# A hybrid decoder layer on one core: the mixer's weights split once, kept as parts in DRAM and loaded as parts from then on

## The chip, the core and the metric

The kernel runs on one core of a Trainium2 chip. The metric is the device time of one launch in microseconds (us), taken as the median of the runs. Names used below: PE is the matmul engine, ACT the scalar engine, DVE the vector engine, POOL the gpsimd engine, SP the engine that only issues DMAs here. POOL issues DMAs too, on a queue of its own (q0 in the profile; SP's is q1).

## What is computed

One decoder layer in float32: a mixer of three head groups (gated linear attention, a short gated convolution, cross-attention into 256 memory tokens), a layer norm, a feed-forward part and a second layer norm. What matters here is that every projection multiplies the 2048 x 1024 activations by weights that are the same for all tokens:

```
z = h @ w_in                                   # 1024 x 2576, gives q, k, v, g, a_low, conv and xq columns
...                                            # GLA, short conv, cross-attention
mix = concatenate([y_gla, y_conv, y_xa]) @ w_out        # 1024 x 1024
x = layer_norm(alpha * x + mix)
ff = square(relu(x @ w_ff1)) @ w_ff2
out = layer_norm(alpha * x + ff)
```

## The kernel before

A float32 product is made of three matmuls of rounded parts: each operand is split into a high part (the value rounded to the matmul's fp32r format) and a low part (value minus high part), and `three` sums low x high, high x low and high x high.

The mixer goes over the 2048 tokens in four blocks of 512 (t = 0 to 3). A block uses 28 weight tiles of 128 x 1024 floats (512 KB), called slots 0 to 27: slots 0 to 3 and 8 to 11 are tiles of w_out (they make the output of the block before), slots 4 to 7 and 12 to 27 are tiles of w_in; 16 to 19 (`J_V`) make the values v. A slot is used by 24 matmuls with 512 columns. After block 3 eight more slots (t = 4, 0 to 7) make the last block's output. In block 0 slots 0 to 3 hold the memory's key and value weights and there are no output tiles.

Each use of a slot takes three steps. SP loads the tile into one of two buffers `raw`. ACT writes the high part into `w_hi[slot % 4]`, once the slot four places earlier, which had that place of the ring, has been multiplied. DVE writes the low part into `w_lo[slot % 4]`. PE waits for the low part by `lo_done`. All engines' orders are written out by hand in `mixer_block`; `next_split(t, j)` in ACT's and DVE's orders splits the slot four places after j. So every tile is loaded and split four times in a launch, once per block.

In block 0, around the values, the orders are these. PE multiplies slots 16 to 19 by row pieces, then goes in rounds c = 0 to 3: `score(c)`, three quarters of a column tile from slot 20 on, `attend(c)`. `attend(c)` needs the probabilities that DVE's `mask_scores(c)` makes from the scores, the rows of v that ACT copies out (`v_rows`), and the bank `ob` that ACT empties by `copy_o`. DVE's order there is `mask_scores(0)`, split of slot 22, `update_state(0)`, `mask_scores(1)`, split of slot 23. ACT's order is split of slots 20 and 21, copy of the first v rows, split of slot 22, the other three copies, split of slot 23, `copy_o`. POOL waits there until the second of the four v row tiles is done (`main_done` 14), then issues the loads of the next block's four row tiles of x (512 KB each).

The feed-forward part that follows the mixer uses the same ring and the same split for its own weights.

Of the kernel before, what the change touches and what calls it, by code (L numbers as in the profile page):

```python
# [51 lines left out]
AUX_LOW, AUX_GATE, AUX_GLA, AUX_PAIR, AUX_USES = 0, 1, 3, 7, 17  # L52
ACT_STEPS_FIRST, ACT_STEPS = 12, 24
# [21 lines left out]
def hybrid_layer(nc, x, mem, w_in, w_gate_up, b_gate, conv_w, gla_norm_g, w_mem_kv, w_out,  # L75
# [34 lines left out]
    with ExitStack() as ctx:  # L110
# [132 lines left out]
        raw_landed = [sem(f"raw_landed{i}") for i in range(RAW)]  # L243
        hi_done, lo_done, row_used = sem("hi_done"), sem("lo_done"), sem("row_used")
# [11 lines left out]
        first_landed = [sem(f"first_landed{i}") for i in range(4)]  # L256
# [24 lines left out]
        ff.first_slot = 28 * NBLK + 4  # L281
        ff.h_dram = nc.dram_tensor("h_dram", (2, 7, 16, P, 512), F32, kind="Internal").ap()
# [23 lines left out]

        def raw_turn(t, j):
            if isinstance(t, int) and t == 0 and j < 8:
                return j // RAW if j < RAW else j // RAW - 1
            return (4 // RAW) * (7 * t - 1) + j // RAW - 1  # L310
# [25 lines left out]
        @block.sync  # L336
        def _(sp):
            def load(t, j, source):
                if slot_n(t, j) in (4, 5):
                    sp.wait_ge(lo_done, slot_n(t, j) - 3)  # L340
                else:
                    sp.wait_ge(lo_done, slot_n(t, j) - RAW + 1)
# [28 lines left out]
            for i in range(4):  # L371
                load(NBLK, i, slot_source(J_OUT_A + i))
            for i in range(4):
                load(NBLK, 4 + i, slot_source(J_OUT_B + i))
            sp.wait_ge(lo_done, ff.first_slot - 1)
# [10 lines left out]
        def _(pool):  # L386
# [83 lines left out]
        def _(pe):  # L470
            three = three_products(pe)

            def transposes(u_sc, j):
# [8 lines left out]
            def column_quarter(t, j, q):  # L482

                if q == 0:
                    pe.wait_ge(lo_done, slot_n(t, j) + 1)
# [13 lines left out]
            def row_piece(t, j0, i, c, a_hi, a_lo, kt0):  # L499

                j = j0 + i
                if c == 0:
                    pe.wait_ge(lo_done, slot_n(t, j) + 1)
# [279 lines left out]
        def reuse(eng, t, j):  # L783

            if isinstance(t, int) and t == 0 and j < 16:
                if 4 <= j < 8:
                    eng.wait_ge(main_done, j - 3 if j < 6 else 4)
                elif j >= 12:
                    eng.wait_ge(main_done, slot_n(0, j - 8) + 1)
                return  # L790
            p = j - 4
            group = {0: 0, 8: 1, 16: 2}.get(p - p % 4)
            if isinstance(t, int) and t == NBLK and p >= 4:
                group = 1
            if p < 0 or group is None or p % 4 == 3:
                eng.wait_ge(main_done, slot_n(t, p) + 1)
            else:
                eng.wait_ge(row_used, 9 * t - 6 + 3 * group + p % 4 + 1)


        @block.scalar
        def _(act):
# [10 lines left out]
            def next_split(t, j):  # L813

                split(*following(t, j))
# [280 lines left out]
            split(NBLK, 4)  # L1096
# [3 lines left out]
            split(NBLK, 5)  # L1100
# [4 lines left out]
            split(NBLK, 6)  # L1105
# [5 lines left out]
            split(NBLK, 7)  # L1111
# [20 lines left out]
        def _(dve):  # L1132
            def split(t, j):

                dve.wait_ge(hi_done, slot_n(t, j) + 1)
# [4 lines left out]
            def next_split(t, j):  # L1140
                split(*following(t, j))
# [368 lines left out]
            split(NBLK, 4)  # L1510
# [3 lines left out]
            split(NBLK, 5)  # L1514
# [8 lines left out]
            split(NBLK, 6)  # L1523
# [5 lines left out]
            split(NBLK, 7)  # L1529
# [244 lines left out]
def slot_low(dve, ff, m):  # L1774
# [3 lines left out]
    dve.wait_ge(ff.hi_done, ff.first_slot + m + 1)  # L1778
# [5 lines left out]
def feed_forward(nc, block, ff, w1_v, w2_rows, normed, out_rows, ln1_g, ln1_b, ln2_g, ln2_b, HALF, NT):  # L1784
# [9 lines left out]
    FIRST = ff.first_slot  # L1794
# [49 lines left out]
    def _(sp):  # L1844
# [4 lines left out]
        def load(hf, p, k):  # L1849

            s = KF * place(hf, p) + k
            if s < 4:
                sp.wait_ge(lo_done, FIRST + EXPAND_SLOTS - 2 + max(s - 1, 0))
            else:
                sp.wait_ge(lo_done, FIRST + EXPAND_SLOTS + s - 3)
# [13 lines left out]
        for chunk in range(CHUNKS):  # L1869
# [5 lines left out]
            if chunk + 1 < CHUNKS:  # L1875
                sp.wait_ge(lo_done, FIRST + PRODUCTS * chunk + 5)
                for b in range(2):
                    sp.dma_start(w1_block(ff.w_raw[b]), w1_source(w1_v, chunk + 1, b)).then_inc(ff.w1_landed[b], 16)
                for b in range(2, 4):
                    sp.wait_ge(lo_done, FIRST + PRODUCTS * chunk + 4 + b)  # L1880
# [113 lines left out]
    def _(pe):  # L1994
        three = three_products(pe)

        def expand(chunk):

            a, b = pairs[chunk % 2], pairs[1 - chunk % 2]
            for o in range(PRODUCTS):  # L2000
# [3 lines left out]
                pe.wait_ge(lo_done, n + 1)  # L2004
# [34 lines left out]
        def contract(hf, p):  # L2039
# [9 lines left out]
            for k in range(KF):  # L2049
# [4 lines left out]
                pe.wait_ge(lo_done, FIRST + EXPAND_SLOTS + KF * place(hf, p) + k + 1)  # L2054
# [8 lines left out]
        for hf in range(2):  # L2063
            for p in SEQUENCE[hf]:
                contract(hf, p)
                if hf == 1 and p == 4:
                    for k in range(KF - BY_TILE, KF):
                        pe.wait_ge(lo_done, FIRST + EXPAND_SLOTS + KF * place(hf, p) + k + 1)
# [7 lines left out]
        for t in range(4):  # L2076
            for k in range(KF - TAIL_K, KF):
                if t == 0:
                    pe.wait_ge(lo_done, FIRST + EXPAND_SLOTS + CONTRACT_SLOTS + KF * 6 + k + 1)
# [337 lines left out]
```

## Time and profile before

| | us |
|---|---|
| median of 3 runs (2059.72 to 2060.63) | 2059.97 |
| the profiled execution, own time | 2059.97 |
| its span from first to last instruction | 2058.2 |
| PE busy in the span | 2042.5 |
| DVE busy | 1424.0 |
| ACT busy | 976.8 |

The time is 1.8 us more than the span. PE's busy time is the union of its matmuls, whose ends are modelled: a 512-column matmul shows 0.39 us, but the next one starts before it ends. The rate of PE is therefore read from the distance of starts.

### The profile page before, as it was taken

The numbers are of one execution on the slowest core, as the hardware profiler recorded it, in microseconds if no ns is written. First come the engines' busy times: TensorE is split into PE (matmuls) and PEld (weight loads), VectorE is DVE, ScalarE is ACT, GpSimd is POOL, SyncE is SP. The second block draws the span as 40 slices with busy tenths as digits, with TensorE's granted clock in tenths as the row PEclk, the third lists the DMA queues.
The fourth block names the chain that finished last, engine by engine and source line by source line (L and its number), as shares of the span: only waits on it lengthen the run. The fifth ranks groups of instructions, "written<-read, shape, count | busy, mean of one in ns | idle before, by whom it ended". The sixth has DMA issues, their size and how long they took to land. (4 is left out here: it accounts for less than half of the span.)

```text
span 2058.2 us, 29111 instructions
## 1 busy us (share of the span) xinstructions
PE 2042.5 (99%) x11424; PEld 1679.4 (82%) x11424; DVE 1424.0 (69%) x2131; ACT 976.8 (47%) x1323; POOL 223.6 (11%) x391
## 2 busy tenths in 40 slices
PE   9999999999999999999999999999999999999998
PEld 8778788778777878888888888888888888888887
DVE  6687668756866688766757776766656668766477
ACT  5454544455445447655546544545433334433333
POOL 3000000000000003245301121111100000000000
PEclk9999999999999999999999999999999999999999
DMA  6143252425142525367566787776977657756664
GB/s 188 53 122 116 70 167 60 134 62 170 57 123 62 175 68 168 126 227 217 190 225 209 251 315 265 271 279 236 339 245 267 194 193 230 241 195 194 193 219 162
DMA packets 244329, 374.36 MB, mean 182 GB/s; under 512 B 18032, under 2 KB 119504, under 8 KB 244192
## 3 DMA queue, kind: packets, MB, share of 16 engines
q1 hardware_dynamic: 213536, 275.82, 41.4%
q0 software_dynamic: 30656, 96.67, 13.9%
q8 instruction: 91, 1.49, 0.3%
q14 instruction: 46, 0.38, 0.1%
HBM read 272.81 MB, written 99.61 MB: 181 GB/s over the span
## 5 line engine op out<-in xcount | busy, mean ns | idle before, releaser
L1781 DVE TENSOR_TENSOR w_lo<-w_b,w_hi 128x1024 fp32r<-128x1024 f32 x142 | 173.6, 1224 | 154.3 <-ACT w_hi L1748 154.0
L1748 ACT ACTIVATE w_hi<-raw 128x1024 fp32r<-128x1024 f32 x142 | 150.1, 1059 | 232.3 <-PE main L71 98.3
L1781 DVE TENSOR_TENSOR w_lo<-raw,w_hi 128x1024 fp32r<-128x1024 f32 x142 | 173.7, 1224 | 111.4 <-ACT w_hi L1748 111.2
L1748 ACT ACTIVATE w_hi<-w_b 128x1024 fp32r<-128x1024 f32 x142 | 150.0, 1057 | 157.5 <-PE aux L71 79.7
L69 PE MATMUL main<-xT_lo,w_hi 128*128 128x512 f32 x512 | 210.4, 411 | 0.0
L71 PE MATMUL main<-xT_hi,w_hi 128*128 128x512 f32 x512 | 200.1, 391 | 0.0
L70 PE MATMUL main<-xT_hi,w_lo 128*128 128x512 f32 x512 | 199.7, 390 | 0.0
L1137 DVE TENSOR_TENSOR w_lo<-raw,w_hi 128x1024 fp32r<-128x1024 f32 x114 | 138.8, 1221 | 70.9 <-ACT w_hi L811 69.2
L69 PE MATMUL main<-x_lo,w_hi 128*128 128x512 f32 x448 | 174.3, 389 | 0.2 <-ACT z L2092 0.2
L69 PE MATMUL sc<-x_lo,w_hi 128*128 128x512 f32 x448 | 174.3, 389 | 0.2 <-ACT z L2092 0.2
L70 PE MATMUL sc<-x_hi,w_lo 128*128 128x512 f32 x448 | 174.3, 389 | 0.0
L70 PE MATMUL main<-x_hi,w_lo 128*128 128x512 f32 x448 | 174.3, 389 | 0.0
L71 PE MATMUL sc<-x_hi,w_hi 128*128 128x512 f32 x448 | 174.3, 389 | 0.0
L71 PE MATMUL main<-x_hi,w_hi 128*128 128x512 f32 x448 | 174.3, 389 | 0.0
L811 ACT ACTIVATE w_hi<-raw 128x1024 fp32r<-128x1024 f32 x114 | 120.2, 1056 | 73.9 <-DMA raw<-in_w_in_dram 29.3
L69 PE MATMUL main<-w_lo,w_hi 128*128 128x512 f32 x384 | 149.4, 389 | 0.0
L70 PE MATMUL main<-w_hi,w_lo 128*128 128x512 f32 x384 | 149.4, 389 | 0.0
L71 PE MATMUL main<-w_hi 128*128 128x512 f32 x384 | 149.4, 389 | 0.0
L69 PEld LDWEIGHTS main<-xT_lo,w_hi 128*128 128x128 f32 x512 | 96.1, 188 | 24.2 <-issue 4.8
L70 PEld LDWEIGHTS main<-xT_hi,w_lo 128*128 128x128 f32 x512 | 96.3, 188 | 21.2 <-issue 2.9
L71 PEld LDWEIGHTS main<-xT_hi,w_hi 128*128 128x128 f32 x512 | 96.1, 188 | 21.1
L69 PE MATMUL main<-w_lo,y_hi 128*128 128x512 f32 (+1 forms) x272 | 108.5, 399 | 0.0
(306 smaller groups left out, 4499.4 us busy)
## 6 DMA issues: line engine op xcount, KB each, us to landing
raw<-in_w_in_dram SPq DMA_DIRECT2D x80, 512.0 KB, 3.9
h_dram<-z SPq DMA_DIRECT2D x64, 512.0 KB, 4.0
raw<-h_dram SPq DMA_DIRECT2D x112, 256.0 KB, 2.7
w_b<-h_dram SPq DMA_DIRECT2D x112, 256.0 KB, 2.8
h_dram<-h_s SPq DMA_DIRECT2D x48, 512.0 KB, 4.0
raw<-in_w_out_dram SPq DMA_DIRECT2D x32, 512.0 KB, 3.5
raw<-in_w_ff_dram SPq DMA_DIRECT2D x32, 512.0 KB, 6.2
w_b<-in_w_ff_dram SPq DMA_DIRECT2D x32, 512.0 KB, 6.2
```

What stands on the lines that cost most here:

```text
L69: pe.matmul(dst, a_hi, b_lo, start=first, stop=False, skip_group_check=onto)
L70: pe.matmul(dst, a_lo, b_hi, start=False, stop=False, skip_group_check=onto)
L71: return pe.matmul(dst, a_hi, b_hi, start=False, stop=last, skip_group_check=onto)
L811: act.activation(w_hi[:, j % RING, :], raw[:, j % RAW, :], ACT.Copy).then_inc(hi_done, 1)
L1137: dve.tensor_tensor(w_lo[:, j % RING, :], src, w_hi[:, j % RING, :].bitcast(F32), ALU.subtract).then_inc(lo_done, 1)
L1748: act.activation(hi, slot_tile(ff, m), ACT.Copy).then_inc(ff.hi_done, 1)
L1781: dve.tensor_tensor(lo, slot_tile(ff, m), hi.bitcast(F32), ALU.subtract).then_inc(ff.lo_done, 1)
```

## The change

The split of a tile is made once. In block 0 for slots 18 to 27 and in block 1 for slots 0 to 17, POOL stores both parts of the tile to DRAM (`parts_dram`) after DVE has written the low part. The ten late slots of block 1, all slots of blocks 2 and 3 and the eight slots after block 3 are no longer loaded raw and split; SP loads their two parts straight into `w_hi` and `w_lo`. Where a slot's place in the ring was stored from, the next writer of that place waits for the store (`saved`). SP now does the wait for the place that ACT did (`reuse`). 116 splits in the mixer become 42; the feed-forward part's counts are shifted accordingly. Of the eight slots after block 3 the loads of the last four now stand behind the first two loads of feed-forward weights.

```
+SAVED_LATE = 18
...
+        parts_dram = nc.dram_tensor("parts_dram", (28, 2, P, 1024), F32, kind="Internal").ap()
...
-            eng.wait_ge(lo_done, 28 * NBLK)
+            eng.wait_ge(lo_done, ff.first_split)
...
+        for t, j in slots:
+            saved_n[t, j] = stores[j % RING]
+            if t == 0 or t == 1 and j < SAVED_LATE:
+                split_n[t, j] = len(split_n)
+                stores[j % RING] += 1 if (t == 0) == (j >= SAVED_LATE) else 0
+            else:
+                loads[j % RING] += 1
+                loaded_n[t, j] = loads[j % RING]
...
+        def reuse(eng, t, j):
...
+                elif j >= 12:
+                    eng.wait_ge(main_done, slot_n(0, j - 8) + 1)
+                    eng.wait_ge(saved[j % RING], 32 * saved_n[t, j])
+                return
+            eng.wait_ge(saved[j % RING], 32 * saved_n[t, j])
...
+            def load_parts(t, j):
+                reuse(sp, t, j)
+                for i in range(2):
+                    sp.dma_start((w_hi, w_lo)[i][:, j % RING, :].bitcast(F32), parts_dram[weights_of(t, j), i, :, :]
+                                 ).then_inc(loaded[j % RING], 16)
+
             for t in range(1, NBLK):
                 for j in range(28):
-                    load(t, j, slot_source(j))
...
+                    if (t, j) in split_n:
+                        load(t, j, slot_source(j))
+                    else:
+                        load_parts(t, j)
+            for j in range(4):
+                load_parts(NBLK, j)
+            sp.wait_ge(lo_done, ff.first_split)
             sp.dma_start(w1_block(ff.w_raw[0]), w1_source(w1_v, 0, 0)).then_inc(ff.w1_landed[0], 16)
-            sp.wait_ge(lo_done, ff.first_slot)
             sp.dma_start(w1_block(ff.w_raw[1]), w1_source(w1_v, 0, 1)).then_inc(ff.w1_landed[1], 16)
+            for j in range(4, 8):
+                load_parts(NBLK, j)
...
+            def store_parts(t, j):
+                pool.wait_ge(lo_done, split_n[t, j] + 1)
+                for i in range(2):
+                    pool.dma_start(parts_dram[weights_of(t, j), i, :, :], (w_hi, w_lo)[i][:, j % RING, :].bitcast(F32)
+                                   ).then_inc(saved[j % RING], 16)
+
             pool.wait_ge(main_done, 14)
             for j in range(4):
                 transposed(0, j)
                 load_rows(1, j, x_landed)
+            for j in range(SAVED_LATE, 28):
+                store_parts(0, j)
             def mixer_block(t, next_t, landed):
                 for j in range(4):
+                    if t == 1:
+                        store_parts(1, j)
                     transposed(t, j)
                     load_rows(t - 1, j, res_landed)
+                if t == 1:
+                    for j in range(4, SAVED_LATE):
+                        store_parts(1, j)
...
+            def weights_ready(t, j):
+                if (t, j) in split_n:
+                    pe.wait_ge(lo_done, split_n[t, j] + 1)
+                else:
+                    pe.wait_ge(loaded[j % RING], 16 + 32 * loaded_n[t, j])
...
             def next_split(t, j):
 
-                split(*following(t, j))
+                if following(t, j) in split_n:
+                    split(*following(t, j))
...
-            split(NBLK, 4)
             x_evacuate(act, ff, 0)
```

What this does to the engines' orders is seen at three places. The first is POOL's order from the last constants of block 0 on. Before (L425 loads rows of x, L434 stores normed rows):

```order
L421 DMA g_col<-in_ln_g_dram 128x8x1
L421 DMA b_col<-in_ln_b_dram 128x8x1
L425 DMA rows<-in_x_dram 128x1024 [waits sc_done1,main_done,sc_done0]
L425 DMA rows<-in_x_dram 128x1024 [waits sc_done0,sc_done1] x7
L434 DMA normed_dram<-rows 128x1024 [waits ln_out] x4
```

Now (L475 loads rows of x, L489 stores parts; the first pair of L489 is slot 18, the next slot 19):

```order
L471 DMA g_col<-in_ln_g_dram 128x8x1
L471 DMA b_col<-in_ln_b_dram 128x8x1
L475 DMA rows<-in_x_dram 128x1024 [waits sc_done1,main_done,sc_done0]
L475 DMA rows<-in_x_dram 128x1024 [waits sc_done0,sc_done1] x3
L489 DMA parts_dram<-w_hi 128x1024 [waits lo_done]
L489 DMA parts_dram<-w_lo 128x1024
L489 DMA parts_dram<-w_hi 128x1024 [waits lo_done]
L489 DMA parts_dram<-w_lo 128x1024
```

The stores of the ten late slots of block 0 stand behind the four row loads of the next block, on the same queue, and ahead of block 1's first row load.

The second place is ACT's order in block 0 around the values. Before (L811 is the split's high part; the rows are slots 20, 21, the first copy of v, slot 22, three copies, slot 23, `copy_o`):

```order
L811 ACTIVATE w_hi<-raw 128x1024 [waits row_used,raw_landed0]
L811 ACTIVATE w_hi<-raw 128x1024 [waits row_used,raw_landed1]
L922 ACTIVATE v_rows<-main 128x512 [waits main_done]
L811 ACTIVATE w_hi<-raw 128x1024 [waits row_used,raw_landed0]
L922 ACTIVATE v_rows<-main 128x512 [waits main_done] x3
L811 ACTIVATE w_hi<-raw 128x1024 [waits main_done,raw_landed1]
L886 ACTIVATE oT<-ob 128x2x128 [waits yraw_ready,ob_done]
```

Now (L862 is the split's high part):

```order
L862 ACTIVATE w_hi<-raw 128x1024 [waits row_used,saved0,raw_landed0]
L862 ACTIVATE w_hi<-raw 128x1024 [waits row_used,saved1,raw_landed1]
L974 ACTIVATE v_rows<-main 128x512 [waits main_done]
L862 ACTIVATE w_hi<-raw 128x1024 [waits row_used,saved2,raw_landed0]
L974 ACTIVATE v_rows<-main 128x512 [waits main_done] x3
L862 ACTIVATE w_hi<-raw 128x1024 [waits main_done,saved3,raw_landed1]
L938 ACTIVATE oT<-ob 128x2x128 [waits yraw_ready,ob_done]
```

The order is the same, and each split has a wait more. For slots 20 and 21 the count waited for is zero. Slot 22 takes the place of slot 18 and waits for both its stores; slot 23 waits for those of slot 19.

The third place is SP's order in block 1 from the loads of slots 8 to 11 on. Before (L345 is the raw load):

```order
L345 DMA raw<-in_w_out_dram 128x2x512 [waits lo_done] x4
L345 DMA raw<-in_w_in_dram 128x8x128 [waits lo_done] x4
L345 DMA raw<-in_w_in_dram 128x2x512 [waits lo_done] x4
L345 DMA raw<-in_w_in_dram 128x8x128 [waits lo_done] x8
L345 DMA raw<-in_w_out_dram 128x2x512 [waits lo_done] x4
```

Now (L387 is the raw load, L413 the load of parts; the first L413 is slot 18):

```order
L387 DMA raw<-in_w_out_dram 128x2x512 [waits lo_done] x4
L387 DMA raw<-in_w_in_dram 128x8x128 [waits lo_done] x4
L387 DMA raw<-in_w_in_dram 128x2x512 [waits lo_done] x2
L413 DMA w_hi<-parts_dram 128x1024 [waits main_done,saved2]
L413 DMA w_lo<-parts_dram 128x1024
L413 DMA w_hi<-parts_dram 128x1024 [waits main_done,saved3]
L413 DMA w_lo<-parts_dram 128x1024
```

From slot 18 of block 1 on a slot has two DMAs of 512 KB instead of one, and they start only when PE is done with the ring's place, where a raw load started as soon as a raw buffer was free.

## Rows read from the trace of the kernel before

**Rows 1.** The page's head and its busy time by engine.
```profile
span 2058.2 us, 29111 instructions
PE 2042.5 (99%) x11424; PEld 1679.4 (82%) x11424; DVE 1424.0 (69%) x2131; ACT 976.8 (47%) x1323; POOL 223.6 (11%) x391
```

**Rows 2.** Waits of PE, blocks 2 and 3 (377 to 800 us): total, times, longest.
```profile
PE aux L587 <- DVE state L1232: 1.3, 4, 0.4
PE sc L608 <- DVE xp L1340: 1.3, 2, 0.6
PE ob L574 <- DVE xpT L1226: 0.5, 2, 0.3
PE sc L1652 <- DMA x_piece<-normed_dram: 0.3, 1, 0.3
```

**Rows 3.** Costliest groups of the page: the mixer's splits (busy, mean ns | idle before).
```profile
L1137 DVE TENSOR_TENSOR w_lo<-raw,w_hi 128x1024 fp32r<-128x1024 f32 x114 | 138.8, 1221 | 70.9 <-ACT w_hi L811 69.2
L811 ACT ACTIVATE w_hi<-raw 128x1024 fp32r<-128x1024 f32 x114 | 120.2, 1056 | 73.9 <-DMA raw<-in_w_in_dram 29.3
```

**Rows 4.** Timeline of POOL in block 0: start, length, idle before.
```profile
109.61 2.14 POOL L425 DMA_DIRECT2D rows<-in_x_dram  x4 [85.78 <-PE main L71]
```

**Rows 5.** First and last of those four DMAs: KB, us from issue to landing.
```profile
rows<-in_x_dram POOLq DMA_DIRECT2D x1, 512.0 KB, 4.8
...
rows<-in_x_dram POOLq DMA_DIRECT2D x1, 512.0 KB, 8.2
```

**Rows 6.** Timeline of ACT in block 0, slots 20 and 22, copies of v rows.
```profile
103.51 1.06 ACT L811 ACTIVATE w_hi<-raw 128x1024 fp32r<-128x1024 f32 x1 [3.50 <-DMA raw<-in_w_in_dram]
...
109.61 1.06 ACT L811 ACTIVATE w_hi<-raw 128x1024 fp32r<-128x1024 f32 x1 [1.33 <-DMA raw<-in_w_in_dram]
110.58 1.79 ACT L922 ACTIVATE v_rows<-main 128x512 f32<-128x512 f32 x3
```

**Rows 7.** Timeline of DVE there.
```profile
104.60 1.23 DVE L1137 TENSOR_TENSOR w_lo<-raw,w_hi 128x1024 fp32r<-128x1024 f32 x1 [4.22 <-ACT w_hi L811]
...
113.04 0.71 DVE L1232 SCALAR_TENSOR_TENSOR state<-state,decay_last,aux 64x128 f32<-64x128 f32 x2 [0.78 <-PE aux L579]
114.08 0.49 DVE L1212 TENSOR_SCALAR xpT<-ident,sc 128x128 f32<-128x128 f32 x2 [0.34 <-PE sc L558]
...
117.29 0.36 DVE L1226 COPY_PREDICATED xpT<-masks,sc 128x64 f32<-128x64 uint8 x2
```

**Rows 8.** Timeline of PE there: where `attend(1)` begins.
```profile
118.19 0.38 PE L574 MATMUL ob<-xpT,v_rows 128*128 128x128 f32 x2
```

**Rows 9.** Timeline of PE at its start: 128-column products that wait for nothing.
```profile
1.58 3.35 PE L742 MATMUL main<-ident 128*128 128x128 f32 x14 [1.58 <-POOL ident L389]
...
7.30 2.84 PE L742 MATMUL main<-ident 128*128 128x128 f32 x24
```

**Rows 10.** PE's last matmul; a later stretch (third-last column: granted clock).
```profile
2050.74 0.39 PE L71 MATMUL aux<-w_hi 128*128 128x512 f32 x1
...
2054.00:2058.00 4.00, 0.00 (x0) 0.00 (x0) 1.75 (x3) 0.00 (x0) 0.00 (x0) 0.50 0.35 131
```

**Rows 11.** Timeline of PE in block 2: one slot between two other products.
```profile
414.28 0.40 PE L644 MATMUL aux<-lowT,w_gate 96*128 96x512 f32 x1
...
419.98 0.40 PE L644 MATMUL aux<-lowT,w_gate 96*128 96x512 f32 x1
```

**Rows 12.** DMA issues of the page, then those of 297.8 to 302 us.
```profile
raw<-in_w_in_dram SPq DMA_DIRECT2D x80, 512.0 KB, 3.9
normed_dram<-rows POOLq DMA_DIRECT2D x16, 512.0 KB, 3.3
...
raw<-in_w_in_dram SPq DMA_DIRECT2D x2, 512.0 KB, 10.3
```

**Rows 13.** Busy time by stretches: us, PE (x), PEld (x), DVE (x), ACT (x).
```profile
1000.00:1100.00 100.00, 100.00 (x443) 82.81 (x442) 62.03 (x59) 52.34 (x54) 13.38 (x21) 1.00 0.56 187
2030.00:2045.00 15.00, 15.00 (x67) 12.22 (x66) 12.24 (x17) 2.98 (x6) 0.00 (x0) 1.00 0.12 46
```

More of the change, by code:

```diff
@@ L243, in hybrid_layer @@
         raw_landed = [sem(f"raw_landed{i}") for i in range(RAW)]
+        saved = [sem(f"saved{i}") for i in range(RING)]
+        loaded = [sem(f"loaded{i}") for i in range(RING)]
         hi_done, lo_done, row_used = sem("hi_done"), sem("lo_done"), sem("row_used")
@@ L255, in hybrid_layer @@
         kv_landed = [sem(f"kv_landed{i}") for i in range(2)]
-        first_landed = [sem(f"first_landed{i}") for i in range(4)]
+        first_landed = loaded
         mem_done, mem_free = sem("mem_done"), sem("mem_free")
@@ L305, in turn, with weights_of @@
             return 7 * t - 1 + j // 4
+        slots = [(0, j) for j in range(28) if not J_OUT_B <= j < J_OUT_B + 4]
+        slots += [(t, j) for t in range(1, NBLK) for j in range(28)] + [(NBLK, j) for j in range(8)]
+        split_n, saved_n, loaded_n = {}, {}, {}
+        stores, loads = [0] * RING, [0] * RING
+        for t, j in slots:
[6 more added lines that the diff above has]
+                loaded_n[t, j] = loads[j % RING]
+        assert len(split_n) == ff.first_split
         def raw_turn(t, j):
-            if isinstance(t, int) and t == 0 and j < 8:
+            if t == 0 and j < 8:
                 return j // RAW if j < RAW else j // RAW - 1
-            return (4 // RAW) * (7 * t - 1) + j // RAW - 1
+            return split_n[t, j] // RAW - 1
+        def weights_of(t, j):
+            return J_OUT_B + j - 4 if t == NBLK and j >= 4 else j
+        def reuse(eng, t, j):
+            if t == 0 and j < 16:
+                if 4 <= j < 8:
+                    eng.wait_ge(main_done, j - 3 if j < 6 else 4)
+                elif j >= 12:
[3 more added lines that the diff above has]
+            eng.wait_ge(saved[j % RING], 32 * saved_n[t, j])
+            p = j - 4
+            group = {0: 0, 8: 1, 16: 2}.get(p - p % 4)
+            if t == NBLK and p >= 4:
+                group = 1
+            if p < 0 or group is None or p % 4 == 3:
+                eng.wait_ge(main_done, slot_n(t, p) + 1)
+            else:
+                eng.wait_ge(row_used, 9 * t - 6 + 3 * group + p % 4 + 1)
         def following(t, j):
@@ L341, in load @@
                 else:
-                    sp.wait_ge(lo_done, slot_n(t, j) - RAW + 1)
+                    sp.wait_ge(lo_done, split_n[t, j] - RAW + 1)
                 shape = source.shape
@@ L484, in column_quarter @@
                 if q == 0:
-                    pe.wait_ge(lo_done, slot_n(t, j) + 1)
+                    weights_ready(t, j)
                     pe.wait_ge(main_free[j % 4], turn(t, j))
@@ L502, in row_piece @@
                 if c == 0:
-                    pe.wait_ge(lo_done, slot_n(t, j) + 1)
+                    weights_ready(t, j)
                 if i == 0:
@@ L781, in _ @@
                     x_transposes(pe, ff, X_PIECES.index(piece))
[L783 to L798, printed above, removed]
         @block.scalar
@@ L1099, in _ @@
             x_high(act, ff, 0, 1)
-            split(NBLK, 5)
             x_evacuate(act, ff, 1)
@@ L1104, in _ @@
             x_evacuate(act, ff, 2)
-            split(NBLK, 6)
             x_high(act, ff, 2, 0)
@@ L1110, in _ @@
             x_high(act, ff, 3, 1)
-            split(NBLK, 7)
             x_evacuate(act, ff, 4)
@@ L1140, in next_split @@
             def next_split(t, j):
-                split(*following(t, j))
+                if following(t, j) in split_n:
+                    split(*following(t, j))
             def tile_done(t, j):
@@ L1509, in _ @@
             steps = Steps(dve, dve_step, DVE_STEPS_FIRST + DVE_STEPS * (NBLK - 1))
-            split(NBLK, 4)
             x_sums(dve, ff, 0)
@@ L1513, in _ @@
             x_low(dve, ff, 0, 1)
-            split(NBLK, 5)
             x_sums(dve, ff, 1)
@@ L1522, in _ @@
             output_tile(NBLK, 0, 0, 1)
-            split(NBLK, 6)
             x_sums(dve, ff, 3)
@@ L1528, in _ @@
             x_low(dve, ff, 3, 1)
-            split(NBLK, 7)
             x_sums(dve, ff, 4)
@@ L1777, in slot_low @@
     hi, lo = slot_place(ff, m)
-    dve.wait_ge(ff.hi_done, ff.first_slot + m + 1)
+    dve.wait_ge(ff.hi_done, ff.first_split + m + 1)
     if LAST_HELD <= s < LAST_HELD + 4:
@@ L1852, in load @@
             if s < 4:
-                sp.wait_ge(lo_done, FIRST + EXPAND_SLOTS - 2 + max(s - 1, 0))
+                sp.wait_ge(lo_done, SPLITS + EXPAND_SLOTS - 2 + max(s - 1, 0))
             else:
-                sp.wait_ge(lo_done, FIRST + EXPAND_SLOTS + s - 3)
+                sp.wait_ge(lo_done, SPLITS + EXPAND_SLOTS + s - 3)
             dst, landed = ff.w_raw[s % 4], ff.fb_landed[s % 4]
@@ L1875, in _ @@
             if chunk + 1 < CHUNKS:
-                sp.wait_ge(lo_done, FIRST + PRODUCTS * chunk + 5)
+                sp.wait_ge(lo_done, SPLITS + PRODUCTS * chunk + 5)
                 for b in range(2):
@@ L2003, in expand @@
                 on = b if o in (1, 3, 5) else a
-                pe.wait_ge(lo_done, n + 1)
+                pe.wait_ge(lo_done, SPLITS + m + 1)
                 if m == 0:
@@ L2053, in contract @@
                     continue
-                pe.wait_ge(lo_done, FIRST + EXPAND_SLOTS + KF * place(hf, p) + k + 1)
+                pe.wait_ge(lo_done, SPLITS + EXPAND_SLOTS + KF * place(hf, p) + k + 1)
                 for t in range(4):
@@ L2067, in _ @@
                     for k in range(KF - BY_TILE, KF):
-                        pe.wait_ge(lo_done, FIRST + EXPAND_SLOTS + KF * place(hf, p) + k + 1)
+                        pe.wait_ge(lo_done, SPLITS + EXPAND_SLOTS + KF * place(hf, p) + k + 1)
                     for t in range(4):
```

15 lines of the change are left out of this document (6 added, 9 removed).

## The prediction

> **What bounds the kernel now.** I read the page's head first: PE is busy 2042.5 of 2058.2 us, DVE 69% and ACT 47% [rows 1]. So PE sets the time, and a stretch of work that leaves DVE, ACT or the DMA queues is worth only what PE waited for it. The waits of PE come next. In blocks 2 and 3, where the change takes every split away, they sum to 3.4 us [rows 2]. That is the ceiling of what the change can give back, and it has to be set against whatever new wait it makes. The third view is the timeline around the first place where a store must have landed before the ring is written again; it decides the case.
>
> **What is removed.** 74 splits go (116 become 42): 74 x 1.056 = 78 us of ACT and 74 x 1.221 = 90 us of DVE [rows 3]. PE's matmuls hide them: were that cover gone they would cost up to 90 us, but as it is they are worth only the part of the 3.4 us that stands behind a split. Of the four waits, the softmax one (0.6 us, once a block) has the split of a column tile on ACT and on DVE just ahead in the chain, so I count both, 1.3 us. The wait for `state` (four, 1.3 us) follows a run of DVE work without a split in it in its longer cases; I count one of its 0.3 us. The wait for `xpT` stands behind the convolution, not a split: nothing. The x piece (0.3 us) is issued by POOL after DVE's last low parts of the mixer, two of which go: 0.3 us. Gain 1.9 us; bounds 0 and 3.4.
>
> **What is added, and hidden.** POOL issues 28 x 2 stores. Four DMA issues take 2.14 us [rows 4], so a slot's pair takes 1.1 us and all of them 30 us of an engine that is busy 11% [rows 1]. Behind them in POOL's order stand row loads; their cover is the same as before, since each store of block 1 is ready before the transposes that the row load waits for. In blocks 2 and 3 a slot's load is 1 MB instead of 512 KB and starts only when PE has left the ring's place. PE takes 24 products a slot; 25 equal products take 414.28 to 419.98 = 5.7 us, so a slot takes 5.5 us and the load has three other slots, 16 us, to arrive [rows 11]. A 512 KB load lands 3.9 us after its issue, and 10.3 us in the worst crowd, beside POOL's burst of row loads [rows 12]. The second half of a pair follows its first by 1.25 to 1.7 us (below), so a pair needs 5 to 12 us: covered, with 4 us left in the worst stretch. If that cover went, each slot would cost what it is late.
>
> **The new wait.** Slot 22 of block 0 goes into the place of slot 18, and ACT may not write it until both stores of slot 18 have landed. Those stores can't be early: POOL first waits for the second v row tile and issues four row loads from 109.61 for 2.14 us [rows 4], so slot 18's pair is issued at 111.75 and 112.3. ACT starts slot 22's high part at 109.61 in the kernel before [rows 6]. So ACT's order stops there, with the copies of v rows 1 to 3, slot 23 and the copy out of `ob` behind it, and DVE's order stops at slot 22's low part, with `update_state(0)` and `mask_scores(1)` behind it. PE's `attend(1)` needs that mask.
>
> When does slot 18's second store land? It is the sixth of six 512 KB transfers on POOL's queue. The first row load lands 4.8 us after 109.61, at 114.4, and the fourth, issued at 111.2, 8.2 us later, at 119.4 [rows 5]. That is 1.67 us a transfer, with one raw load of 512 KB from SP beside them, which now waits for slot 22's low part; without it the same rows give 5.0 us for four transfers, 1.25 each. I take 1.4: 114.4 + 5 x 1.4 = 121.4. A store on its own lands 3.3 us after its issue [rows 12]; were it not held behind the row loads at all, it would be 112.3 + 3.3 = 115.6. That is the lower end; the upper one is 1.67 and one more transfer beside it, 114.4 + 6 x 1.67 = 124.4.
>
> From there to PE: DVE's low part starts 1.09 us after ACT's high part (104.60 against 103.51) [rows 6, 7] and takes 1.23; the state update takes 0.71; the mask takes from 114.08 to 117.65, 3.57 [rows 7]. Sum 6.6 us, so `attend(1)` starts at 128.0 instead of 118.19 [rows 8]. PE loses 9.8 us; with the ends of the landing, 4.0 and 12.8. ACT does not decide: its copies (1.8 us) and slot 23's high part (1.06 [rows 6]), which waits for slot 19's pair 2.8 us later, end about 126. The next rounds start late by the same amount and find their stores landed, so nothing is added there.
>
> The Trainium skill prices such a queue in "DMA: Bandwidth & Descriptors", section "Anatomy of one DMA — SWDGE (gpsimd) path": about 2.0 us and the bytes over 436 GB/s. As an estimate by that page six transfers of 524 KB take 9.2 us, the pair lands at 118.8, and the loss would be 7.2 us instead of 9.8. The row of the four loads, 9.8 us for four of them with one other transfer beside, is slower than the page's line, and it is the row that I use.
>
> **PE's clock.** PE's last matmul ends at 2051.1, and in the stretch from 2054 on the granted clock is 0.50, the 1.2 GHz level [rows 10]: PE has done nothing for less than 3 us by then. At the start the first fourteen 128-column products take 3.35 us, 0.24 each, and the later twenty-four 2.84, 0.12 each [rows 9], so after idling PE works at half its rate for about 4 us. An idle stretch of 9.8 us should end in the same way. Half of 4 us is lost: 2.0 us. Bounds: 0 if the clock holds, and 3 if the slow stretch is 6 us, up to the row of twenty-four.
>
> **Sum.** The profiled execution took 2059.97 us, which is also the median of the runs. 2059.97 + 9.8 + 2.0 - 1.9 = 2069.9 us, 0.5% slower. Its own bounds: 2059.97 + 4.0 + 0 - 3.4 = 2060.6 and 2059.97 + 12.8 + 3 - 0 = 2075.8.
>
> **Rivals.**
> Rival 1, the stores overtake the row loads: they land about 3.3 us after issue and the loss is 4.0 us. PE idles too briefly for me to be sure of the clock. For it: 16 DMA engines share the work and nothing in a row says that the queue is strictly in turn. Against it: the four row loads land one after the other. Time 2059.97 + 4.0 + 0 to 2 - 1.9 = 2062.1 to 2064.1, at the edge of what can be told.
>
> Rival 2, the parts come late in the later blocks: POOL's stores of rows and loads of rows (eight transfers) meet SP's 1 MB a slot. A raw load took 10.3 us in that crowd; if a pair took 20 us, PE would wait 4 us for it, for two or three slots in each of blocks 1 to 3, some 30 us. Against it: the next uses in that stretch are the slow rounds of scores. Time about 2070 + 30 = 2100, or 2075 to 2080 with one slot a block.
>
> Rival 3, not slower: PE's matmuls themselves go faster where ACT and DVE no longer write 78 and 90 us of parts beside them. The 74 slots are 74 x 24 = 1776 products; each has to start 5.6 ns sooner to bring back the 9.9 us. Against it: 443 products in 100 us with DVE 62% and ACT 52% busy, and 67 in 15 us with ACT at 20% [rows 13], 226 and 224 ns apart, where an edge of the window is worth more than the difference. It decides from 5.6 ns on; the rows leave 2 at most.
>
> Rival 4, the change does nothing to the time: slot 22's wait is over before ACT reaches it. It would have to be over by 111.5 to hide behind the 6.6 us up to 118.19, and its stores are issued later than that. I give it no chance of its own.
>
> **How the numbers follow.** The forecast 0.75, rival 1 0.12, rival 2 0.09, rival 3 0.04. A measurement of this kernel tells about 0.2% from no change, 4.1 us: faster than 2055.9 or slower than 2064.1. The forecast lies above 2064.1 but for its lowest tenth; rival 1 is nearly all within; rival 2 is slower; rival 3 is half faster, half within. Faster 0.03, same 0.13, slower 0.84. The range 2063.5 to 2076 holds the forecast with nearly all of its bounds and the upper edge of rival 1, and leaves out most of rivals 2 and 3.
>
> **What would show it.** In the changed trace: slot 18's stores issued near 112 and landed near 121; ACT idle before slot 22's high part about 12 us with a store as its releaser; one idle stretch of PE of about 10 us before `attend(1)` of block 0, its granted clock down for some us after; no softmax wait of 0.6 us in blocks 2 and 3; no wait of PE for parts; blocks 2 and 3 about 1 us shorter each. I am wrong if PE waits elsewhere than there for more than 2 us, if the landing lies outside 115.6 to 124.4, or if the clock holds.

## The result, and the profile after

| | before | after |
|---|---|---|
| median, us | 2059.91 (2059.72 to 2060.63, 4 runs) | 2070.42 (2070.20 to 2071.94, 4 runs) |
| ratio of times, 95% interval | | 1.0051 [1.0039, 1.0062] |
| span of the profiled execution | 2058.2 | 2068.8 |

The change makes the kernel 10.5 us slower. The forecast was 2069.9, slower. Of all executions below one alone, of the kernel with 78 extra products, ran at a lower mean clock (0.85, 2275.94 us); it is left out of that kernel's median. The views follow in the order of the prediction's steps; the group of before that a view answers to is named.

The head of the page of after, against [rows 1], says that the work left where it should:

```profile
span 2068.8 us, 29094 instructions
PE 2044.7 (99%) x11424; PEld 1682.2 (81%) x11424; DVE 1339.0 (65%) x2057; ACT 905.7 (44%) x1249; POOL 252.5 (12%) x447
```

DVE lost 85 us of work and ACT 71, and the span grew by 10.6. The whole case lies in where PE waits.

**The stall.** POOL's timeline of after (start, length, idle before), against [rows 4]:

```profile
110.31 2.14 POOL L475 DMA_DIRECT2D rows<-in_x_dram  x4 [85.83 <-PE main L72]
112.44 0.54 POOL L489 DMA_DIRECT2D parts_dram<-w_hi  x1
112.96 0.53 POOL L489 DMA_DIRECT2D parts_dram<-w_lo  x1
```

The DMA issues of after in two narrow windows (KB, us from issue to landing): the first row load, and slot 18's second store.

```profile
rows<-in_x_dram POOLq DMA_DIRECT2D x1, 512.0 KB, 4.7
...
parts_dram<-w_lo POOLq DMA_DIRECT2D x1, 512.0 KB, 9.4
```

So the first of the six transfers lands at 115.0 and the sixth at 122.4: 1.47 us each on average. ACT's timeline of after, against [rows 6]; its second row is slot 22:

```profile
108.38 0.60 ACT L974 ACTIVATE v_rows<-main 128x512 f32<-128x512 f32 x1 [1.60 <-PE main L72]
122.43 1.06 ACT L862 ACTIVATE w_hi<-raw 128x1024 fp32r<-128x1024 f32 x1 [13.45 <-DMA parts_dram<-w_lo]
```

DVE's timeline of after, against [rows 7]: the low part of the same slot.

```profile
123.52 1.22 DVE L1185 TENSOR_TENSOR w_lo<-raw,w_hi 128x1024 fp32r<-128x1024 f32 x1 [11.99 <-ACT w_hi L862]
```

PE's timeline of after: the first products of `attend(1)`, against [rows 8], and of `attend(2)`.

```profile
129.04 0.77 PE L643 MATMUL ob<-xpT,v_rows 128*128 128x128 f32 x2 [10.00 <-DVE xpT L1275]
...
137.73 0.38 PE L643 MATMUL ob<-xpT,v_rows 128*128 128x128 f32 x2
```

In the timeline of before `attend(1)` is the row of [rows 8], and `attend(2)` is this one:

```profile
124.80 0.38 PE L574 MATMUL ob<-xpT,v_rows 128*128 128x128 f32 x2
```

The chain reads backwards: PE stood idle 10.0 us for a mask of DVE; DVE had stood 12.0 us for slot 22's high part; ACT had stood 13.5 us for the landing of slot 18's low part in DRAM. The bracket names the end of the wait, not its cause. The cause is two steps further up, in POOL's order.

**The clock.** `attend(2)` follows `attend(1)` by 8.69 us, where it was 6.61. Stretches of after (third-last column: the granted clock):

```profile
100.00:123.30 23.30, 19.04 (x199) 15.37 (x198) 6.32 (x13) 4.18 (x5) 6.33 (x12) 1.00 0.82 267
123.50:133.50 10.00, 4.46 (x73) 3.92 (x73) 6.54 (x16) 3.15 (x6) 2.11 (x4) 0.50 1.05 397
```

PE had been idle since 119.0 when the clock fell to the 1.2 GHz level near 123.4, and it worked from 129.0 on at that level until about 133.6. That costs 2.1 us on top of the idle time.

**The gain.** PE's waits of after in blocks 2 and 3 (377 to 820 us, since block 3 ends later here: total, times, longest), against [rows 2], where there were four lines and 3.4 us:

```profile
PE aux L656 <- DVE state L1281: 1.1, 4, 0.3
```

No wait for parts is among them. The page's DMA issues of after show why (us to landing); the second load of a pair is issued 0.36 us after the first and lands 4.4 us after its own issue. From a pair's first issue to its last landing the median is 4.8 us and the longest of the 74 takes 9.9, with 16 us to spend [rows 11]:

```profile
w_hi<-parts_dram SPq DMA_DIRECT2D x74, 512.0 KB, 3.3
w_lo<-parts_dram SPq DMA_DIRECT2D x74, 512.0 KB, 4.4
```

**The ledger**, from starts of matching matmuls (after minus before): +0.69 us before the values, +10.17 at the stall, +2.07 from the clock, -3.00 from there to the end of the mixer (-3.2 in blocks 2 and 3, +0.2 ahead of them), +0.62 in the feed-forward part; the sum is 10.55. The last matmul of PE in after, against [rows 10], is later by just that:

```profile
2061.29 0.39 PE L72 MATMUL aux<-w_hi 128*128 128x512 f32 x1
```

The two small terms are not the change's. The first is the start of the 24 products of [rows 9], at 7.97 us instead of 7.30; in the profiles of other variants, whose orders are the same there, it lay between 6.67 and 8.18. The second is a wait of PE for ACT's `z`, 1.0 us in total against 0.4, which was anything from 0 to 1.8 us in the other variants.

### The profile page after: what moved, and what is told of

Read it like the earlier page. It is cut to its first block and busy times, and to the rows that moved or that the text cites. A ratio compares the mean times of both kernels' runs of the same rounds, so it can differ in the third digit from the quotient of the medians.

```text
span 2068.8 us, 29094 instructions
## 1 busy us (share of the span) xinstructions
PE 2044.7 (99%) x11424; PEld 1682.2 (81%) x11424; DVE 1339.0 (65%) x2057; ACT 905.7 (44%) x1249; POOL 252.5 (12%) x447
## 5 line engine op out<-in xcount | busy, mean ns | idle before, releaser
L1793 ACT ACTIVATE w_hi<-raw 128x1024 fp32r<-128x1024 f32 x142 | 150.1, 1059 | 231.5 <-PE main L72 93.2
L1826 DVE TENSOR_TENSOR w_lo<-raw,w_hi 128x1024 fp32r<-128x1024 f32 x142 | 173.7, 1224 | 110.9 <-ACT w_hi L1793 110.8
L72 PE MATMUL main<-w_hi,y_hi 128*128 128x512 f32 (+1 forms) x272 | 104.6, 384 | 0.0
L71 PE MATMUL main<-w_hi,y_lo 128*128 128x512 f32 (+1 forms) x272 | 104.4, 384 | 0.0
```

Of the source, the lines that this page charges most:

```text
L71: pe.matmul(dst, a_lo, b_hi, start=False, stop=False, skip_group_check=onto)
L72: return pe.matmul(dst, a_hi, b_hi, start=False, stop=last, skip_group_check=onto)
L1793: act.activation(hi, slot_tile(ff, m), ACT.Copy).then_inc(ff.hi_done, 1)
L1826: dve.tensor_tensor(lo, slot_tile(ff, m), hi.bitcast(F32), ALU.subtract).then_inc(ff.lo_done, 1)
```

## The experiments

The theory on record: the loss is one wait, slot 22's split for slot 18's stores, which stand behind four row loads on POOL's queue, and the clock that this wait costs; the gain in the later blocks is there in any case. The rival: the stores cost by their traffic, wherever they are issued. The kernel before had a median of 2060.6 us on the chip of the first four experiments (15 runs), 2060.5 on that of the next three (17) and 2061.0 on that of the last two (18).

**Stores of slots 18 and 19 ahead of POOL's wait and of the row loads.**

```
+            for j in range(SAVED_LATE, SAVED_LATE + 2):
+                store_parts(0, j)
             pool.wait_ge(main_done, 14)
             ...
-            for j in range(SAVED_LATE, 28):
+            for j in range(SAVED_LATE + 2, 28):
                 store_parts(0, j)
```

> The changed kernel with the stores of slots 18 and 19 of block 0 ahead of the wait for the second v row tile, so that they are issued as soon as their low parts exist, near 101 us. Theory (the whole loss is slot 22's wait for slot 18's stores, which stand behind that wait and four row loads): the 10.0 us idle stretch of PE and the 2.1 us lost at the lower clock both go, 2070.4 - 12.1 = 2058.3 us, from 2057.5 to 2059.5; PE waits under 0.5 us before attend(1). Rival (the loss is the traffic of 28 MB of stores and twice the bytes per load): nothing that matters moves, 2068 to 2070.5.

Measured: 2071.88 us, ratio 1.0056 [1.0044, 1.0069]. The theory failed: the stores landed by 109.4 and the time did not move. PE's waits from 100 to 145 us:

```profile
PE ob L645 <- issue: 4.7, 1, 4.7
PE ob L645 <- DVE xpT L1277: 4.6, 1, 4.6
```

ACT's timeline of this kernel, slots 21 and 23:

```profile
110.53 1.06 ACT L864 ACTIVATE w_hi<-raw 128x1024 fp32r<-128x1024 f32 x1 [5.63 <-DMA raw<-in_w_in_dram]
...
128.93 1.06 ACT L864 ACTIVATE w_hi<-raw 128x1024 fp32r<-128x1024 f32 x1 [14.18 <-DMA raw<-in_w_in_dram]
```

And its DMA issues in two narrow windows, the raw loads of these two slots:

```profile
raw<-in_w_in_dram SPq DMA_DIRECT2D x1, 512.0 KB, 10.0
...
raw<-in_w_in_dram SPq DMA_DIRECT2D x1, 512.0 KB, 16.0
```

The releaser is now a raw load. Slot 21's, issued at 100.5 between the four stores, took 10.0 us, where it takes 4.6 in after. There are two raw buffers, so slot 23's load may be issued only after slot 21's split; it went out at 112.9 instead of 108.1, straight into the crowd of row loads, and took 16.0 us. Behind slot 23's split on ACT stands the copy that empties `ob`, and PE waited for that. The clock fell twice. So the waits were exchanged for others, and there is a second limit beside the store's place: what a raw load meets on its way.

**The same two pairs behind POOL's wait, ahead of the row loads.**

```
             pool.wait_ge(main_done, 14)
+            for j in range(SAVED_LATE, SAVED_LATE + 2):
+                store_parts(0, j)
             for j in range(4):
                 transposed(0, j)
                 load_rows(1, j, x_landed)
             ...
```

> The changed kernel with the stores of slots 18 and 19 of block 0 issued after the wait for the second v row tile but ahead of the four row loads. Theory (held store, priced by the queue): slot 18's pair is issued at 110.3 and 110.9 and lands near 115 instead of 122.4, so attend(1) starts 3 us late instead of 10: 2058.3 + 3 = 2061.3 us, or up to 2063.4 if the clock falls in an idle stretch of 3 us. Rival (the store itself takes long, whatever stands ahead of it): the pair still lands after 120 and the time stays at 2069 to 2070.5. Rival traffic: 2068 to 2070.5.

Measured: 2063.42 us, 1.0012 [1.0003, 1.0021]. ACT's timeline, slot 22:

```profile
113.69 1.06 ACT L864 ACTIVATE w_hi<-raw 128x1024 fp32r<-128x1024 f32 x1 [5.90 <-DMA parts_dram<-w_lo]
```

PE's waits from 100 to 145 us:

```profile
PE ob L645 <- DVE xpT L1277: 2.6, 2, 2.5
```

The stretch behind the longer one, with its clock:

```profile
120.70:124.00 3.30, 3.30 (x63) 2.74 (x64) 1.33 (x3) 0.38 (x1) 1.06 (x2) 0.50 0.98 315
```

Nothing but the place of four stores, ahead of four row loads instead of behind them, differs from after, and the idle time goes from 10.0 to 2.5 us, the time down by about 7.7. The queue order is shown as the cause of the long wait. Here the raw loads of slots 22 and 23 were issued by 107.3 and ran ahead of the crowd.

**The kernel before, with stores and their waits, nothing loaded as parts.** Every split stays.

```
+            def store_parts(t, j):
+                pool.wait_ge(lo_done, slot_n(t, j) + 1)
+                for i in range(2):
+                    pool.dma_start(parts_dram[j, i, :, :], (w_hi, w_lo)[i][:, j % RING, :].bitcast(F32)
+                                   ).then_inc(saved[j % RING], 16)
...
+            if saved_n[t, j]:
+                eng.wait_ge(saved[j % RING], 32 * saved_n[t, j])
```

> The kernel before with the 28 pairs of stores and their waits alone: every tile is still loaded raw and split in every block, the stored parts are never read. Theory: the stores bring the whole loss (10.0 idle + 2.1 clock) and the loads of parts the gain of about 3 us, so 2059.9 + 12.1 = 2072.0 us, from 2071 to 2073.5, with PE's waits of blocks 2 and 3 at 3.4 us as before. Rival (the loads of parts take part in the loss): under 2070.

Measured: 2074.36 us, 1.0069 [1.0054, 1.0085], 9.9 us of idle PE at `attend(1)`. PE's waits in blocks 2 and 3:

```profile
PE aux L612 <- DVE state L1259: 1.4, 4, 0.4
PE sc L633 <- DVE xp L1367: 1.3, 2, 0.6
PE ob L599 <- DVE xpT L1253: 0.5, 2, 0.2
```

The loss is all there without any use of the parts. The waits for `xp` and `xpT` stay as in [rows 2], so their end in after belongs to the splits that went. The x piece's wait is missing here as well, although every split is kept, and it stays, with 0.2 to 0.4 us, in four profiles of kernels whose splits went (the first experiment, whose row follows, slot 18's pair alone, everything in block 1, and the second of the boundary at 20). So that one is not the change's.

```profile
PE sc L1699 <- DMA x_piece<-normed_dram: 0.3, 1, 0.3
```

The loss is 13.7 us, 1.6 more than the 12.1 expected: in the profile the clock stayed down for 13.6 us instead of 10.2, and PE waited 1.0 us in block 1 for `xpT`, where after waited 0.2.

**PE kept busy in its idle time**, first with 78 products of 128 columns, whose results are not used.

```
+                    if t == 0 and c == 1:
+                        pe.wait_ge(main_free[J_B0 % 4], turn(t, J_B0))
+                        for _ in range(78):
+                            pe.matmul(main[J_B0 % 4][:, 0:P], ident[:, :], ident[:, :], start=True, stop=True)
```

> The changed kernel with 78 more products of 128 columns ahead of the three quarters before attend(1) of block 0, in a bank that is overwritten after them, so PE works through 9.2 of the 10.0 us. Theory on the clock: the granted clock stays at 1.0, attend(1) starts when it did or a little later, and the 2.1 us after it come back: 2070.4 - 2.1 = 2068.3 us, from 2067.5 to 2069. Rival (the slow stretch after the wait is the small products waiting for DVE, not the clock): 2070 to 2071.

Measured: 2074.68 us (2074.34 to 2075.86, 3 runs), 1.0070 [1.0054, 1.0085]. PE's timeline:

```profile
114.54 17.68 PE L762 MATMUL main<-ident 128*128 128x128 f32 x156
```

The dose was wrong: one such float32 product is two matmul instructions, 0.227 us together, so PE was kept busy 7.7 us longer than it had stood idle. The clock stayed at 1.00 and `attend(2)` followed `attend(1)` by 6.62 us, but the time says nothing. With `range(39)`:

> The changed kernel with 39 extra products of 128 columns placed on PE ahead of the quarters of attend(1) in block 0, results unused. In the first try 78 such products took 17.7 us, so these take 8.8 us and fill all but about 1.2 us of the 10.0 us for which PE stands idle there in the changed kernel. Theory (the idle time itself drops the granted clock, which costs 2.1 us between attend(1) and attend(2)): the clock stays at 1.0, attend(2) follows attend(1) by 6.6 us instead of 8.7, and the time is 2.1 us below the changed kernel's: 2068.3, or up to 2069.0 on a chip where the kernel before has 2060.6. Rival (the clock falls for another reason, or the products push attend(1) back): the time equals the changed kernel's or more, 2070.4 to 2071.5.

Measured: 2069.31 us (2067.65 to 2077.21, 4 runs), 1.0050 [1.0033, 1.0067]; the profiled execution took 2068.0. PE's timeline:

```profile
114.87 8.97 PE L762 MATMUL main<-ident 128*128 128x128 f32 x78
129.06 0.46 PE L643 MATMUL ob<-xpT,v_rows 128*128 128x128 f32 x2 [1.12 <-DVE xpT L1279]
...
135.73 0.38 PE L643 MATMUL ob<-xpT,v_rows 128*128 128x128 f32 x2
```

Two stretches of it, the end of the products and then the wait with the work behind it:

```profile
119.00:128.00 9.00, 8.94 (x62) 7.88 (x60) 3.99 (x10) 3.85 (x6) 1.06 (x2) 1.00 1.03 417
128.00:136.00 8.00, 6.94 (x93) 5.91 (x94) 6.06 (x19) 0.39 (x1) 1.06 (x2) 1.00 1.06 385
```

`attend(1)` starts where it does in after (129.06 and 129.04), the clock holds, and `attend(2)` follows by 6.67 us instead of 8.69. That PE's idling costs 2.0 us of clock in the stall is shown by the profile; the medians, with few and scattered runs, only agree with it.

**Slot 18's pair alone ahead of the row loads**, slot 19's behind them: half the dose of the first experiment.

```
+            store_parts(0, SAVED_LATE)
             pool.wait_ge(main_done, 14)
             ...
-            for j in range(SAVED_LATE, 28):
+            for j in range(SAVED_LATE + 1, 28):
```

> The changed kernel with the pair of stores of slot 18 alone issued ahead of the row loads of x (near 100 us), as in the first experiment but without slot 19's pair, which stays behind the row loads. Theory now (two limits: stores beside raw loads delay these, and a store behind the row loads holds the split behind it): raw slot 21, issued beside two stores instead of four, lands about 2.5 us late instead of 5.4, so attend(0) waits 1.5 to 2.5 us; slot 22's split no longer waits, but slot 23's waits for slot 19's stores (landing near 122 us), and behind it on ACT stands the copy that empties ob, so attend(1) still waits 4 to 6 us. Sum: 2060.6 + 0.7 - 3.0 + 7 + 1.5 for the clock = 2066.8, range 2064 to 2069. Rival (slot 22's store alone was the limit): no wait at attend(1) and a time of 2058 to 2061.

Measured: 2067.41 us, 1.0033 [1.0021, 1.0045]. PE's waits from 100 to 145 us:

```profile
PE ob L644 <- issue: 3.4, 1, 3.4
PE ob L644 <- DVE xpT L1276: 2.0, 1, 2.0
```

Its DMA issues in three narrow windows: slot 21's raw load, slot 23's raw load, slot 19's second store.

```profile
raw<-in_w_in_dram SPq DMA_DIRECT2D x1, 512.0 KB, 7.4
...
raw<-in_w_in_dram SPq DMA_DIRECT2D x1, 512.0 KB, 12.7
...
parts_dram<-w_lo POOLq DMA_DIRECT2D x1, 512.0 KB, 11.6
```

ACT's timeline, slot 23 and `copy_o`:

```profile
124.04 1.06 ACT L863 ACTIVATE w_hi<-raw 128x1024 fp32r<-128x1024 f32 x1 [11.40 <-issue]
125.00 0.36 ACT L939 ACTIVATE oT<-ob 128x256 f32<-128x256 f32 x1
```

With 0, 2 and 4 stores beside it slot 21's raw load takes 4.6, 7.4 and 10.0 us: about 1.35 us for each. Slot 22's wait for a store is gone, and slot 23's takes over: its split starts at 124.04, when slot 19's store has landed (112.38 + 11.6 = 124.0), and PE's next attend starts 0.2 us after the copy behind it. But slot 23's raw load landed at 122.9, only 1.1 us earlier. Two limits lie almost on each other; taking away one alone gives little.

**Slots 18 and 19 stored in block 1 instead of block 0.**

```
-SAVED_LATE = 18
+SAVED_LATE = 20
...
-        ff.first_split = 42
+        ff.first_split = 44
```

> The boundary of the stored slots is moved from 18 to 20: slots 18 and 19 are stored in block 1 instead of block 0, and split there once more (44 splits in the mixer instead of 42). In block 0 slots 22 and 23 then overwrite places that nothing was stored from, so no split waits for a store around the values; the first one that does is slot 24's, behind slot 20's stores (landing near 122 to 124 us), and slot 24 is multiplied only after the last attend, near 137 us. Theory (the whole loss is the wait of slots 22 and 23 in block 0 and the clock it costs; the gain of 3.0 us in blocks 2 and 3 is there in any case): attend(1) starts within 1 us of its time in the kernel before, TensorE's granted clock stays 1.0 there, and the time is that of the kernel before minus 3.0 us, plus up to 0.7 us that the changed kernels showed before the values: 2057.6 to 2058.5 where the kernel before has 2060.6. Rival (the stores in block 0 cost time wherever they lie, by traffic beside the row loads and the loads of raw tiles): the wait goes on to another tile, raw slot 23 or slot 24, and the time stays at or above that of the kernel before, 2060.6 to 2066.

Measured: 2058.49 us median of 11 runs, 0.9995 [0.9986, 1.0004]. As this is the version that might beat both kernels, it was run once more:

> The kernel with the boundary at 20 once more, unchanged, for a second sample beside the one that stores nothing in block 0. Its first eleven executions lay at 2057.5 to 2059.1 (eight) and 2061.6 to 2062.5 (three). Theory: median 2058 to 2059 again, 2 to 3 us below the kernel before, and if an execution near 2062 is the profiled one, its added time is a wait of 2 to 3 us in block 0 near the late raw loads of slots 24 and 25 (130 to 145 us), which took 17 and 14 us in the first profile. Rival: no such wait, and the median is within 1 us of the kernel before.

Measured: 2058.17 us median of 11 runs (2057.60 to 2060.20), 0.9989 [0.9980, 0.9998]. PE's timeline of its first profile, `attend(1)`:

```profile
118.65 0.38 PE L643 MATMUL ob<-xpT,v_rows 128*128 128x128 f32 x2
```

PE's waits of it in blocks 2 and 3:

```profile
PE aux L656 <- DVE state L1281: 0.9, 3, 0.3
```

ACT's timeline of it, slot 22:

```profile
110.14 1.06 ACT L862 ACTIVATE w_hi<-raw 128x1024 fp32r<-128x1024 f32 x1 [1.39 <-DMA raw<-in_w_in_dram]
```

And its DMA issues near 113 us, the raw load of slot 24:

```profile
raw<-in_w_in_dram SPq DMA_DIRECT2D x1, 512.0 KB, 16.8
```

The clock is 1.00 there throughout. With two more splits of each engine, and four stores moved out of the wrong stretch into block 1, the whole loss is gone: 2.0 and 2.8 us less than before by the medians, where after takes 10.5 more. The remaining stores still crowd, and a raw load takes 16.8 us, but nobody needs slot 24 before 137 us. It is the fastest version here, though 0.1% is below what one comparison of this kernel can tell; the first interval holds 1, the second just does not. Three of the first eleven executions lay near 2062. None of them was profiled, and in the second set the highest was 2060.2; their cause stays open.

**Everything stored in block 1.** `SAVED_LATE = 28`, 52 splits, slots 20 to 27 stored behind POOL's row loads in block 1.

```
-SAVED_LATE = 18
+SAVED_LATE = 28
...
-                    for j in range(4, SAVED_LATE):
+                    for j in range(4, 20):
                         store_parts(1, j)
...
                     load_rows(next_t, j, landed)
+                if t == 1:
+                    for j in range(20, SAVED_LATE):
+                        store_parts(1, j)
```

> Nothing is stored in block 0 any more: all 28 slots are stored in block 1 (52 splits in the mixer), slots 20 to 27 behind POOL's loads of the next rows of x. Block 0 is then the kernel before, engine by engine. Theory (the stores of block 0 were the whole loss): attend(1) of block 0 starts at its time of the kernel before, no PE wait is added in block 1, where the stores of slots 20 to 23 have landed some 10 us before slots 24 to 27 are split, and the gain of blocks 2 and 3 stays at 3.0 us: 2057.0 to 2058.5 where the kernel before has 2060.6, and no execution near 2062 as three of eleven of the kernel with the boundary at 20 had. Rival (the stores cost the same wherever they are, and only moved into block 1): PE waits at attend(1) or at slot 24 of block 1, 300 to 345 us, by 2 to 8 us, and the time is 2060 to 2068.

Measured: 2066.17 us, 1.0024 [1.0013, 1.0034]. The rival's outcome. PE's waits from 300 to 345 us:

```profile
PE ob L646 <- issue: 4.9, 1, 4.9
PE ob L646 <- DVE xpT L1278: 0.5, 1, 0.5
```

ACT's timeline there, slot 23 of block 1:

```profile
323.00 1.06 ACT L865 ACTIVATE w_hi<-raw 128x1024 fp32r<-128x1024 f32 x1 [7.57 <-DMA raw<-in_w_in_dram]
```

And that slot's raw load among the DMA issues:

```profile
raw<-in_w_in_dram SPq DMA_DIRECT2D x1, 512.0 KB, 13.7
```

Block 0 was clean, as expected (`attend(1)` at 118.73). In block 1 the wait is again slot 23's, and this time no store holds the split: the raw load does, issued at 309.2 beside four row loads and the stores of slots 20 and 21, with the copy out of `ob` behind it. In the kernel with the boundary at 20 these slots are loaded as parts in block 1, without a split on ACT.

**What the runs settle.** The theory stands for after itself: moving four stores ahead of four row loads takes 7.7 us off, and leaving two pairs for block 1 takes the whole loss off. As a rule for the kernel it was too narrow. Stores in the stretch around the values can harm in two ways: by a split that waits for them, and by raw loads that they delay.

## Why the prediction was right, and where it was not

- **What bounds, and the ceiling.** Right in what bounds: 85 us less of DVE and 71 less of ACT were worth 3 us at most. The ceiling of 3.4 us was read too low: counted from starts (see the gain), the same nine waits of before cost 4.8 us.
- **The place of the wait.** Right at each link: store issued at 112.4 (112), ACT idle with a store as its releaser, 13.5 us (12), PE idle once, before `attend(1)`.
- **Its size.** Idle 10.0 us against 9.8. The queue took 1.47 us a transfer, not 1.4, and POOL began 0.7 late like everything in that execution, so the store landed at 122.4 instead of 121.4. The chain from the landing to PE took 6.7 instead of 6.6, and ACT's copy out of `ob` ended at 126.3, where about 126 was said. The Trainium skill's line in "DMA: Bandwidth & Descriptors", section "Anatomy of one DMA — SWDGE (gpsimd) path", which it gives for one DMA, gave the estimate of 9.2 us for the six taken together; the trace has 12.1 us (110.31 to 122.36) and does not agree with that use of it. Little else was under way: one raw load landed at 112.5, and SP issued the next at 124.8.
- **The clock.** Right: 2.1 us against 2.0, and its cause was shown by the products put into the idle time.
- **The gain.** This is the step that missed: 3.0 us, not 1.9. Two terms failed. "The wait for `xpT` stands behind the convolution, not a split: nothing" was wrong. It went (0.5 us shown), and it stays where the splits stay: DVE's order is one queue, and a split anywhere ahead in it delays what follows. And the x piece's 0.3 us, put down to two splits that go, came and went with the splits and without them. The rest is a matter of reading. The profile shows a matmul of 512 columns as 0.39 us long while starts are 0.23 apart, so each shown wait behind such a matmul hides 0.16 us more. The five waits that vanished add 5 x 0.16 = 0.8 us to the 2.3 that the wait view lost, 3.1 in all: about 1.6 at the softmax, 0.8 at `xpT`, 0.4 at the x piece and 0.2 at `state`. The change's own gain is nearer 2.6 than 3.0. The ends of the working, 0 and 3.4, still hold both.
- **Cover in the later blocks.** Right: no wait for parts. A pair's second load landed 1.3 us after the first (median of the 74 pairs), where 1.25 to 1.7 was said, and a pair took 4.8 us, at most 9.9, where 5 to 12 was said.
- **Rivals.** Rival 1 fell: the store landed behind all four row loads, at 9.4 us, not 3.3. Rival 2 fell with the wait for parts that never came, and the ledger closes without rival 3's faster products. What the prediction did not see, because after never gets there, is the second limit: the raw loads in the same crowd.

The miss in the gain (1.1 us too little) and the two scattered terms (1.3 us, which the forecast did not hold) nearly cancel. That is luck, and the 0.5 us between forecast and result flatters the working.

## What to carry to other kernels

A store to DRAM that frees a buffer is a new dependence: before adding one, find the first writer of that place and ask what is queued ahead of the store, on its issuing engine, at that moment. Price the crowd both ways, by what the store waits for and by the loads that it delays; where a buffer's load is issued only after the split before it, one late load issues the next one later still. And read a gain from distances between starts, not from the waits shown, and count every instruction ahead in an in-order queue as a part of what a waiter stands behind.

## What the runs showed of the hardware

- Six 512 KB transfers issued in a row on POOL's queue landed in order of issue, 4.7 us after the first issue and then 1.47 us apart on average.
- A raw load of 512 KB on SP's queue took 4.6 us, 7.4 beside two stores of POOL's queue and 10.0 beside four; up to 18.5 us in a crowd (slot 24's, issued at 114.86 with slot 18's pair alone ahead of the row loads).
- After PE had idled 2.5 us the granted clock fell to the 1.2 GHz level for some 3.4 us; after 10.0 us idle it was there for 10.2 us, from the middle of the idle time on; after 1.1 us it did not fall. In between the length does not follow the idle time alone: 3.4 us idle brought 6.8 us at that level, 4.7 us brought 6.8, and 4.9 us brought 3.4 (slot 18's pair alone, the first experiment, everything in block 1). In the first of these three kernels an earlier idle time of 2.0 us brought 3.4 us, which began 1.2 us after PE was back at work.
